# A hybrid decoder layer on eight cores: where the old Conformer rows are copied, when the prefix's states are transposed, and when weight blocks are asked for

### What is the reference?

```python
z, xbc, dt, cf_a, cf_g = split(h @ w_in)
xbc = silu(causal_dwconv(xbc, ssd_buf0, width 4))      # xs, B, C
y, ssm = ssd_scan(xs, softplus(dt + bias), A, B, C, ssm0)
y = rmsnorm((y + d_skip * xs) * silu(z))
u = cf_a * sigmoid(cf_g)
u, cf_buf = causal_dwconv(u, cf_buf0, width 31)
out = concat(y, silu(layernorm(u))) @ w_out            # + residual
f = (silu(g) * v) @ w_down,  g, v = causal_dwconv(rmsnorm(x) @ w_up, width 3)
```

### What does the change do?

Three edits.

1. The copy of the old Conformer rows moves on SP's queue from ahead of the state loads to behind the scan, and takes all 30 rows in one contiguous piece; the host drops the first 4.
2. A prefix state is split into *turn* (transposes, banks 6 and 5 in turn) and *sum*. Two turns stand ahead of a strip and their two sums behind it, from the tenth prefix strip on; the last ten states (`PLEFT`) stand around the first five main strips. DVE's copy of a finished group is a step of its own (`prefix_end`). `XORDER` puts strips 4 to 7, whose place in `xc` is free, early; ACT's exponentials move to strip 0.
3. POOL asks for both blocks of a pair at *g* instead of one at *g* and one at *a*.

```diff
-XORDER = [22, 23, 20, 21, 16, 17, 18, 19] + list(range(16))
+XORDER = [22, 23, 4, 5, 6, 7, 20, 21, 16, 17, 18, 19, 0, 1, 2, 3] + list(range(8, 16))
+PLEFT = {i: [divmod(22 + 2 * i + c, 8) for c in range(2)] for i in range(5)}
...
-    o_cfold = dram_out("o_cfold", [NK, 128, NS * 26])
+    o_cfold = dram_out("o_cfold", [NK, 128, NS * 30])
...
         for i, s in enumerate(PORDER):
+            if i >= 9:
+                out += [("turn", *divmod(2 * (i - 9) + c, 8)) for c in range(2)]
             out.append(("strip", s, i))
+            if i >= 9:
+                out += [("sum", *divmod(2 * (i - 9) + c, 8)) for c in range(2)]
...
-            if i >= 8:
-                out += [("state", (i - 8) // 4, 2 * ((i - 8) % 4) + c) for c in range(2)]
...
-        def prefix_state(g, c):
-            j = (g * 8 + c) % 2
-            claim(6, (DVE, ("ps", g, c)))
+        def prefix_turn(g, c):
+            bt = 6 - c % 2
+            claim(bt, (DVE, ("ps", g, c)))
...
-            if c:
-                prefix_sum(g, c - 1)
-            if c == 7:
-                prefix_sum(g, 7)
...
         for i, s in enumerate(XORDER):
+            for gc in PLEFT.get(i, ()):
+                prefix_turn(*gc)
             x_strip(s)
-            if i < 2:
-                for c in range(4 * i, 4 * i + 4):
-                    prefix_state(3, c)
+            for gc in PLEFT.get(i, ()):
+                prefix_sum(*gc)
...
-            if i == 2:
-                e.wait_ge(PE.sem, PE.of(("ps", 3, 7, "S")))
...
-            if i == 1:
+            if i == 0:
                 e.wait_ge(PE.sem, PE.of(("mdt", "dec_s")))
...
+        def prefix_end(g):
+            e.wait_ge(PE.sem, PE.of(("ps", g, 7, "S")))
+            e.tensor_copy(out=hsave[g], in_=pb[7][:, :]).then_inc(DVE.sem, DVE.up(("ps", g)))
...
         for i, s in enumerate(XORDER):
+            for gc in PLEFT.get(i, ()):
+                prefix_state(*gc)
             x_strip(s, i)
...
+            if i in (0, 4):
+                prefix_end(2 + i // 4)
...
             if kind == "g" and b == 0:
                 ask(n + NSL)
-                n += 1
+                n += 2
                 old_rows(a)
-            elif kind == "a" and b == 0:
-                ask(n + NSL)
-                n += 1
-                if a == 0:
-                    build_diag(0)
+            elif kind == "a" and (a, b) == (0, 0):
+                build_diag(0)
...
         load_old(("c", 0), st_cfc[0], 480)
-        e.dma_start(out=o_cfold.rearrange("k p (q r) -> (k p) q r", r=26), in_=st_cfc.rearrange("k p (q r) -> (k p) q r", r=30)[:, :, 4:30]).then_inc(D2D.sem, D2D.up("all", 16))
         e.wait_ge(POOL.sem, POOL.of(("hst", 0)))
...
             load_old(key, st_ffc[key[1]], 32)
+        e.dma_start(out=o_cfold.rearrange("k p c -> (k p) c"), in_=st_cfc.rearrange("k p c -> (k p) c")).then_inc(D2D.sem, D2D.up("all", 16))
         e.wait_ge(PE.sem, PE.of(("z", 15, 2)))
```

More of the change, by code:

```diff
@@ L392, in prefix_state @@
             for q in range(4):
-                e.transpose(out=pbf(6)[:, q * 128:(q + 1) * 128], in_=xcP[:, 4 + 4 * g + q, c * 128:(c + 1) * 128], identity=ident)
-            e.transpose(out=pbf(6)[:, 512:640], in_=xcP[:, g, c * 128:(c + 1) * 128], identity=ident).then_inc(PE.sem, PE.up(("ps", g, c, "T")))
-            if c:
-                prefix_sum(g, c - 1)
-            if c == 7:
-                prefix_sum(g, 7)
+                e.transpose(out=pbf(bt)[:, q * 128:(q + 1) * 128], in_=xcP[:, 4 + 4 * g + q, c * 128:(c + 1) * 128], identity=ident)
+            e.transpose(out=pbf(bt)[:, 512:640], in_=xcP[:, g, c * 128:(c + 1) * 128], identity=ident).then_inc(PE.sem, PE.up(("ps", g, c, "T")))
         def prefix_sum(g, c):
-            j = (g * 8 + c) % 2
             if c == 0:
@@ L404, in prefix_sum @@
             e.wait_ge(DVE.sem, DVE.of(("ps", g, c)))
-            e.matmul(pb[7][:, :], lhsT=BtP[j], rhs=xwP[j], start=(c == 0), stop=(c == 7)).then_inc(PE.sem, PE.up(("ps", g, c, "S")))
+            e.matmul(pb[7][:, :], lhsT=BtP[c % 2], rhs=xwP[c % 2], start=(c == 0), stop=(c == 7)).then_inc(PE.sem, PE.up(("ps", g, c, "S")))
         def main_dt():
@@ L627, in program_pe @@
                 norm_tile(a)
-            elif kind == "state":
-                prefix_state(a, b)
+            elif kind == "turn":
+                prefix_turn(a, b)
+            elif kind == "sum":
+                prefix_sum(a, b)
             else:
@@ L998, in prefix_state @@
                 e.wait_ge(PE.sem, PE.of(("ps", *divmod(g * 8 + c - 2, 8), "S")))
[L999 to L1003, removed]
+            e.tensor_tensor(out=heads(xwP[j], 128), in0=heads(pbf(6 - j)[:, 0:512], 128), in1=wP[:, c, g * 8:(g + 1) * 8].unsqueeze(2).to_broadcast([128, 8, HP]), op=ALU.mult).then_inc(DVE.sem, DVE.up())
+            e.tensor_copy(out=BtP[j], in_=pbf(6 - j)[:, 512:640]).then_inc(DVE.sem, DVE.up(("ps", g, c)))
+        def prefix_end(g):
+            e.wait_ge(PE.sem, PE.of(("ps", g, 7, "S")))
+            e.tensor_copy(out=hsave[g], in_=pb[7][:, :]).then_inc(DVE.sem, DVE.up(("ps", g)))
         def main_dt():
@@ L1159, in program_dve @@
                 norm_tile(a)
-            elif kind == "state":
+            elif kind == "turn":
                 prefix_state(a, b)
-            else:
+            elif kind == "main_dt":
                 main_dt()
+            if (kind, b) == ("sum", 7):
+                prefix_end(a)
         for i, s in enumerate(XORDER):
+            for gc in PLEFT.get(i, ()):
+                prefix_state(*gc)
             x_strip(s, i)
-            if i < 2:
-                for c in range(4 * i, 4 * i + 4):
-                    prefix_state(3, c)
+            if i in (0, 4):
+                prefix_end(2 + i // 4)
             if i == 0:
@@ L1539 @@
     s_ssdc = np.concatenate([new("o_ssd", c, 24, 3, 51, NS) for c in range(n)])[None]
-    s_cfc = np.concatenate([np.concatenate([new("o_cfold", c, 16, 0, NS * 26, NS), new("o_cf", c, 16, 30, 94, NS)], axis=1) for c in range(n)])[None]
+    s_cfc = np.concatenate([np.concatenate([new("o_cfold", c, 16, 0, NS * 30, NS)[:, 4:], new("o_cf", c, 16, 30, 94, NS)], axis=1) for c in range(n)])[None]
     s_ffc = np.concatenate([new("o_ffn", c, 86, 2, 34, NS) for c in range(n)])[None]
```

### Where does the old version spend its time?

The page is one execution under the profiler, slowest core; times in us unless marked ns, Lnnn a source line. Parts: engine busy times, 40 slices in busy tenths (PEclk is TensorE's granted clock), DMA queues, the critical chain, the costliest instruction groups (busy, mean ns, idle before and its releaser), DMA issues.

```text
span 3020.3 us, 43857 instructions; the slowest of 8 cores (3000.6 to 3020.3 us)
## 1 busy us (share of the span) xinstructions
PE 2485.4 (82%) x16252; PEld 1507.4 (50%) x16252; DVE 1385.5 (46%) x2330; ACT 666.5 (22%) x1429; POOL 449.7 (15%) x529
## 2 busy tenths in 40 slices
PE   3856669920679788887888899999999999999995
PEld 1322346610445455554554456646656665666663
DVE  3653336620355555556524521156642555245523
ACT  3431123310112121212126500022210222022211
POOL 0000000000444434434310000000000000000000
PEclk9977769955789889998899899989999999999997
DMA  7421115499432323233222454434444444444433
GB/s 205 112 47 28 28 23 89 76 32 22 80 81 62 85 68 81 62 71 78 75 40 43 88 129 70 70 61 75 76 69 73 76 75 67 71 81 75 71 62 130
DMA packets 132175, 219.45 MB, mean 73 GB/s; under 512 B 74016, under 2 KB 76448, under 8 KB 130592
## 3 DMA queue, kind: packets, MB, share of 16 engines
q0 software_dynamic: 37552, 133.64, 26.6%
q1 hardware_dynamic: 94416, 83.01, 15.5%
HBM read 320.60 MB, written 33.04 MB: 117 GB/s over the span
## 4 chain that ended last, share of the span: by engine, by line
PE 77%; DVE 9%; another core or an unknown queue 5%; issue 4%; ACT 3%; POOL 1%; DMA 1%; DVEq 0%; ACTq 0%; POOLq 0%; SPq 0%
PE pb L351 23%; PE pb L595 22%; PE pb L609 11%; PE pb L516 7%; PE pb L580 4%; PE pb L576 4%; DVE arena L962 2%; DVE arena L955 1%; PE pb L491 1%; DVE arena L1081 1%; DVE arena L1196 1%; DVE arena L1251 1%; PE pb L520 1%; DMA arena<-wdt 1%
## 5 line engine op out<-in xcount | busy, mean ns | idle before, releaser
L351 PE MATMUL pb<-arena 128*128 128x364 bf16 (+5 forms) x4096 | 788.2, 356 | 3.8 <-ACT arena L831 3.7
L595 PE MATMUL pb<-arena 128*128 128x363 bf16 (+1 forms) x4128 | 653.7, 320 | 4.6 <-DVE arena L1210 2.4
L351 PEld LDWEIGHTS pb<-arena 128*128 128x128 bf16 x4096 | 423.8, 105 | 347.3 <-issue 114.7
L595 PEld LDWEIGHTS pb<-arena 128*128 128x128 bf16 x4128 | 404.4, 98 | 253.5 <-issue 22.7
L962 DVE SCALAR_TENSOR_TENSOR arena<-arena 128x1120 f32<-128x1120 bf16 (+2 forms) x304 | 416.4, 1370 | 31.7
L609 PE MATMUL pb<-arena 128*128 128x363 bf16 (+1 forms) x2064 | 327.1, 321 | 12.9 <-DVE arena L1238 11.8
L959 DVE TENSOR_SCALAR arena<-arena 128x1120 f32<-128x1120 bf16 (+2 forms) x130 | 111.5, 857 | 392.1 <-ACT arena L878 230.5
L609 PEld LDWEIGHTS pb<-arena 128*128 128x128 bf16 x2064 | 203.7, 99 | 133.7 <-issue 18.1
L516 PE MATMUL pb<-arena 128*128 128x342 bf16 x1488 | 228.9, 312 | 6.5 <-POOL arena L1294 6.3
L488 PE MATMUL pb<-arena 128*128 128x4 bf16 x256 | 15.5, 165 | 228.1 <-POOL arena L1282 162.2
L871 ACT CAST arena<-pb 128x364 bf16<-128x364 f32 (+1 forms) x172 | 79.8, 464 | 518.4 <-PE pb L595 518.4
(11 more groups left out here) (183 smaller groups left out, 2328.9 us busy)
## 6 DMA issues: line engine op xcount, KB each, us to landing
arena<-w_in POOLq DMA_DIRECT2D x92, 512.0 KB, 5.2
arena<-w_up POOLq DMA_DIRECT2D x86, 512.0 KB, 5.3
arena<-st_ssm SPq DMA_DIRECT2D x64, 256.0 KB, 2.8
o_sssm<-arena SPq DMA_DIRECT2D x64, 256.0 KB, 2.1
arena<-w_out POOLq DMA_DIRECT2D x32, 512.0 KB, 6.4
arena<-w_down POOLq DMA_DIRECT2D x32, 448.0 KB, 4.8
arena<-xmt SPq DMA_DIRECT2D x5, 1792.0 KB, 8.3
arena<-xres SPq DMA_DIRECT2D x16, 545.0 KB, 16.0
```

The costliest lines, as they stand in the source:

```text
L351: m = e.matmul(pb[b][:, 0:n], lhsT=w, rhs=x, start=(j == 0), stop=(j == len(pieces) - 1))
L595: m = e.matmul(pb[b][:, 0:n], lhsT=wv[:, j, :], rhs=h2T[:, j, c0:c0 + n], start=(j == 0), stop=(j == 15))
```

### What were the times without the change?

| | |
|---|---|
| Time, median of 3 runs | 3026.0 us (lowest 3021.6) |
| Profiled execution: its own time | 3021.4 us |
| Profiled execution: span of the slowest core (core 4) | 3020.3 us |
| Spans of the eight cores | 3000.6 to 3020.3 us |
| Mean granted clock of TensorE, by core | 0.899 to 0.907 |
| Busy: PE, DVE, ACT, POOL | 82%, 46%, 22%, 15% |

### Faster or slower?

New time over old: 0.898, so faster.

| | before | after |
|---|---|---|
| Median of the runs | 3026.0 us | 2707.1 us (2706.3 to 2729.7, 3 runs) |
| Profiled execution: own time | 3021.4 us | 2729.7 us |
| Span of core 4 | 3020.3 us (the slowest) | 2722.7 us (slowest: core 6, 2728.3) |
| Ratio of the times | | 0.898, 95% interval 0.887 to 0.908 |

The forecast was 2711 us. The ratios leave disturbed runs out, so that a kernel's median can lie above what its ratio says.

The account below looks back on a forecast made before the run. It took idle TensorE in four stretches ahead of the MLP as the bound. Savings of 98.6 + 19.3 + 152 + 42 = 312 us off 3021.4 gave 2709, plus 2 for the median: 2711 us, 8-in-10 range 2670 to 2785.

Parts of the forecast that it names:

- Prefix strips: Prefix: transposes ahead of the strip in two banks bring 7.85 us per strip instead of 17.1, saving 98.6 us.
- The cover of 0.5 us: Prefix strips: DVE has the states ready at 7.35 us, PE asks for them at 7.84.
- rival 2: Prefix and first main strips: sums waiting for DVE behind the taps set the pace; 2751 us, chance 0.10.
- Ten states over five main strips: Main dt and first five main strips: idle PE removed, less three new waits, saves 19.3 us, bounds 8 and 30.
- The 143.3 go whole: Before the scan: PE's 143.3 us wait for the first old state vanishes, the main part of the copy's 152 us.
- The requests' 42 us: Scan: asking for two blocks at once removes PE's waits behind POOL; 42 us, bounds 10 and 60.
- after each such wait a tile runs at half clock: Scan: an extra gain beside the 46.5 us of direct waits that the requests remove, given no size.
- rival 1: Scan: the requests pay nothing, as PE's idle time moves on to DVE L1081; 2753 us, chance 0.13.
- The late copy: Behind the scan: the contiguous copy takes 24 us under 177 us of cover and costs 0.
- even 162 would end in time: Behind the scan: a copy as slow as the old 162 us would still fit in the 177 us of cover.
- Rivals 3 and 5: Late copy handed to one DMA engine: 2811 us, chance 0.08 (3); at a slower rate, e.g. 3290 us, 0.01 (5).
- rival 4: Before the scan: the stall comes from the state loads, not the copy; 2863 us, chance 0.02.

Follow-up runs that it names:

- e6: The changed kernel with both sets of transposes in bank 6 alone: 2828.9 us, ratio 0.930 to the kernel before.
- e3: The kernel before with edit 1 alone, the copy contiguous and behind the scan: ratio 0.956, lowest 2889 us.
- e5: The kernel before with edits 1 and 3, the prefix's states left as they were: 2830.7 us, ratio 0.936.
- e4: The changed kernel without edit 3, a pair's blocks again asked for one by one: 2767.8 us, ratio 0.915.
- e7: The changed kernel with the turned sums copied three strips later and states of groups 1 and 2 carried in place: 2684.0 us, ratio 0.884.
- e8: The changed kernel with each set of diagonals built by eight POOL instructions instead of one: 2691.1 us, ratio 0.886.
- e0: The changed kernel again without edits, run beside the kernel before: 2712.0 us, ratio 0.892.
- e2: The kernel before with the copy moved behind the scan but still in runs of 26 floats: 2898 us, ratio 0.957.
- e11: The changed kernel with the late copy written as one run of bytes instead of 2048 rows: 2713.6 us, ratio 0.897.

### Why was the prediction right, and which of its steps missed?

**Prefix strips**: 98.6 us expected, 97.2 measured. The pace was 7.90 us for 7.85, strip 11 started at 195.4 for 194.2, and the two waits for ACT were 1.35 each, as put. The cover of 0.5 us held: no sum waits for DVE inside this stretch beyond 0.4 us, so rival 2 did not come. e6 shows that the second bank carries this term: with one bank main dt begins at 357.5 us on core 4, 8.6 earlier than before instead of 97.2.

**Ten states over five main strips**: 19.3 expected, 20.3 measured. The three new waits were 0.2, 2.5 and 6.1 us for 0.9, 2.4 and 5.6, and DVE's copy at L1027, which the prediction had not named, made PE wait 1.2. The narrow matmuls took 11.9 us for 11.5.

**Copy and requests**: 194 us expected together, 199 measured in the scan on core 4. The sum is close and its split is not: one term was some 18 us too high and the other some 20 too low, and that they cancel is luck. Two steps failed:

- "The 143.3 go whole", and POOL has the first state in time "even though the diagonals come right behind". The first state is in time, the second is not: in e3 PE waits 7.8 us for it, behind a request and the diagonals. The tiles around it still take up to 4.72 us instead of the 2.5 counted (3 us), and 9 us more are lost to slower matmuls later in the scan, which may be the execution and not the edit. Edit 1 is worth 133 us on core 4 and 135 by its ratio, not 152.
- The requests' 42 us, with 60 as the upper bound. e3 to e5 gives 59 by the ratios and 64 on core 4, e4 to the changed kernel 60.5 on core 4 (z tiles at 1284.9 and 1224.4). The step "after each such wait a tile runs at half clock" had no size of its own: 39.7 of the 65 us of the stretch are matmuls that run faster, more than the idle time that went (25.3). Against it, the 7 us counted for L471's wait never came, and of the 14.8 for L1282 half stayed (7.9, now L1286). With the request's wait gone, its releaser DVE is still late where a group begins: 2.27 us at 673.86, POOL's copy at L1334 having waited for the store of the state (7.6 us at most). e7 takes that wait away, and L471's falls from 9.9 to 3.0.

The prediction's argument against rival 1, that the waits counted have POOL as their releaser, is true of L1282 alone; L1105 stood behind POOL at one remove,

```profile
DVE arena L1105 <- POOL arena L1288: 25.6, 8, 3.2
```

in the same stretch of before, and L1089 did not. That fits what went and what stayed.

So rival 1, that the requests pay nothing, is refuted, although its sign is there: the wait for L1082 is at 54.2 us, as it was at 54.4, and is PE's longest in the scan. Part of its cause is POOL's diagonal build, as e8 suggests with 40.5 us beside e0's 62.1; e7, which leaves the build alone, also has less (45.1), so the rest is open.

**The late copy**: cost 0 expected and found. It took 23.2 us (24 expected), under 177 us of cover; e2 shows that even 208 us cost nothing, which confirms "even 162 would end in time" on a worse case. Rivals 3 and 5 needed one DMA engine, which neither the changed kernel nor e11 shows; rival 4 needed late state loads, and ahead of the first old state PE stood idle for 0.5 us, for DVE.

**The rest**: the forecast let everything behind the first z tile stay as it was. That holds for e0 (1478.7 us) and every other trace of core 4 (1477.5 to 1480.3), and not for the profiled execution after the change, which is 19 us longer there. On core 4

```profile
2560.00:2700.00 140.00, 130.47 (x704) 75.84 (x702) 28.42 (x51) 22.06 (x23) 5.80 (x11) 0.80 0.23 40
```

shows a granted clock of 0.80 in the down projection, and core 5 has 0.79 in the same stretch, the other six 0.89 to 0.98. It is a matter of this execution, whose 2729.7 us are the highest of the three, and not of the change. What lowered the clock stays open.

The sum of the terms in that execution, 97.2 + 20.3 + 199.1 = 316.6 us, against 312: 2711 us forecast, 2707.1 median. In e0's trace the first three are 330.6 us together (z tiles at 1210.4 instead of 1541.0). A hit within 4 us is thus closer than one execution tells from another, and in part luck.

### What carries over to other kernels?

A transfer that nobody reads goes behind the last load that somebody waits for in its queue; with 177 us of cover its form doesn't matter, and at the old place its form alone would have paid nearly as much. A matmul chain that shares one bank with a slower reader gets little out of a new order (4 us on core 4 here, 17 at most) until it has a second bank (114), so the two are planned and priced together. A wait that is taken from TensorE is priced twice, as idle time and as the half clock behind it: here the second was as large or larger, 40 us beside 25 in one pair of kernels and 32 beside 30 in the other.

### What did the runs show of the hardware?

**One long GpSimd instruction holds short ones of VectorE, but not every one.** A timeline of the changed kernel, DVE and POOL on core 4:

```profile
527.11 0.68 DVE L1085 TENSOR_TENSOR arena<-arena 114x512 bf16<-114x512 bf16 x1
...
556.43 6.82 POOL L1298 TENSOR_TENSOR arena<-arena 128x3968 bf16<-128x3968 bf16 x1 [4.33 <-PE pb L519]
...
556.74 0.69 DVE L1075 TENSOR_TENSOR arena<-pb,arena 114x512 bf16<-114x512 bf16 x1 [3.17 <-PE pb L451]
...
559.62 4.18 DVE L1085 TENSOR_TENSOR arena<-arena 114x512 bf16<-114x512 bf16 x1
```

The same product takes 0.68 us alone, and 4.18 us when it starts within POOL's instruction; it ends at 563.80, 0.55 us after POOL's (563.25). So it seems to have waited for the end of the other rather than run slower. In eight pieces (e8) its mean falls from 1618 to 989 ns. L1075 starts within the same POOL instruction and takes its usual 0.69 us: one of its inputs lies in PSUM (`pb`), where both of L1085 lie in SBUF (`arena`). The Trainium skill, page "SBUF — State Buffer", section "SBUF: two separate sides", has a VectorE instruction with two SBUF inputs and a GpSimd instruction that reads SBUF hold a shared pair of ports exclusively, each for a whole instruction; the rows agree with that.

**A granted clock between the two levels of 1.2 and 2.4 GHz, on two cores of a die in dense work.** In the profiled execution after the change, cores 6 and 7 had in the prefix

```profile
172.00:269.00 97.00, 89.13 (x392) 40.03 (x390) 61.22 (x97) 27.36 (x36) 4.75 (x9) 0.78 0.26 44
...
172.00:269.00 97.00, 88.77 (x399) 40.21 (x397) 61.11 (x91) 27.10 (x35) 4.75 (x9) 0.78 0.30 49
```

with PE busy for 89.1 and 88.8 of 97 us as on core 4 (89.5), which had 0.97, as the other five had 0.97 to 0.98. On core 6 it was a steady 0.81 from 212 to 252 us and no mix of the two levels: a matmul of 512 columns took 437 ns there (median), 379 on core 4. Cores 4 and 5 had 0.80 and 0.79 in the down projection (above). In e0 cores 6 and 7 had 0.97 and 0.98 in this stretch. In the main strips (360 to 480 us) all eight cores ran dense matmuls at 1.00. No experiment tried for its cause.
